# Turns of a partly filled second token block on TensorE: the whole block, or only the rows present

## The chip, the cores and the metric

One core of a Trainium2 chip runs the whole program. The metric is the device time of one execution in microseconds (us).

## The reference

One encoder block over 1024 tokens of width 1024, in float32: a modulated RMS norm, a combined input projection, eight latent-attention heads and four differential-attention heads, an output projection, and then a top-4-of-32 expert feed-forward layer, followed by a final norm. What matters here is the expert layer:

```python
logits = (t @ w_router + b_router)
top_val, top_idx = lax.top_k(logits, TOP_K)
top_w = jax.nn.softmax(top_val, axis=-1)
# for each expert e, over the tokens that chose it:
act = clamped_swiglu(xb @ w_gate_up[e] + b_gate_up[e])   # 1024 -> 2 x 1024 -> 1024
y = act @ w_down[e] + b_down[e]
# out[token] += y * weight of the token for e
```

## The kernel before

Attention comes first and leaves the normalised rows of x in DRAM (`x_hat`), the running sum (`x_acc`), a table of the tokens of each expert, and the experts ordered by how many tokens they have. The expert stage (lines 1149 to 1566) then makes one **pass** per expert, in that order. `RANK_CAP` (line 34) gives the rows a pass handles: 184, 176, 168, 164, 160, 160, 156, 152, 152, 148, 144, 144, 140, 140, 136, 136, 136 for the first 17 (**wide passes**), and 128 for the others (**narrow passes**). `blocks_of(n)` (line 1184) cuts the rows of a wide pass into a full block of 128 and a second block of n - 128.

- SyncE loads each expert's weights in six pieces of 2 MB (lines 1212 to 1223), each as soon as TensorE is through with that piece for the expert before.
- GpSimd gathers the token rows into `xg[:, b, :]`, block b on the partitions and 1024 columns wide (line 1244), for the next pass as soon as the present ones have been turned, and scatters the results with an add (line 1249). Ahead of the first gather it fills the second block of `xg` with zeros (line 1258) and waits for the fill.
- TensorE turns `xg` so that the width lies on the partitions: `turn_x` (line 1296), four groups g of 256 columns, each of two 128-column pieces kk and of both blocks, so that turns of the full and of the second block alternate. In a wide pass groups 0 to 2 of the next expert are turned in one run between the gate/up products and the down products, and group 3 after the second down product.
- TensorE then forms the gate and up products with 128 weight columns stationary and the n tokens moving (line 1327), 256 products a pass in two halves of 128, and the down products in the same way (line 1345, 64 products a pass). VectorE and ScalarE apply bias, clamp and sigmoid and write `actT` and `yT`.
- `yT` holds the result with the width on the partitions and the tokens in the columns. `turn_y` (line 1304) turns it back, in two halves of four 128-row pieces: first the four of the full block into bank 6, then the four of the second block into bank 7. ScalarE copies each bank into `y` with the token's weight (line 1437), rows present only. The first half is turned behind the sixth down product, the second half behind the first gate/up product of the next pass. VectorE fills `yT` with zeros once, ahead of the first pass (line 1503).

A turn is `pe.transpose(out, in_, identity)`: `in_` is loaded as the stationary operand (LDWEIGHTS, PEld in the profile), the identity streams as the moving operand. Narrow passes have no second block and turn only x and the activations. The order of TensorE's work is written out by hand in `one_pass` (line 1315) and `narrow_pass` (line 1362).

Of the kernel before, what the change touches and what calls it, by code (L numbers as in the profile page):

```python
# [13 lines left out]
P = 128  # L14
# [43 lines left out]
def carve(arena, at, *shape):  # L58

    n = int(np.prod(shape))  # L60
    view = arena[:, at:at + n]
    if len(shape) == 2:
        view = view.rearrange("p (a b) -> p a b", a=shape[0])
    elif len(shape) == 3:
        view = view.rearrange("p (a b c) -> p a b c", a=shape[0], b=shape[1])
    return view, at + n
# [76 lines left out]
def hybrid_block(nc, x, c, positions, w_ada, b_ada, g_norm1, w_in, g_q_norm, w_uq, g_kv_norm, w_ukv,  # L143
# [17 lines left out]
    with ExitStack() as ctx:  # L161
# [5 lines left out]
        bank = [scores[:, b * 512:(b + 1) * 512] for b in range(4)]  # L167
# [4 lines left out]
        ident, at = carve(arena, at, P)  # L172
# [84 lines left out]
        s_cst, s_rows, s_pos, s_lamld, s_brow = map(sem, ("s_cst", "s_rows", "s_pos", "s_lamld", "s_brow"))  # L257
# [510 lines left out]
        def pass_value(eng, i, col, hi):  # L768
            at_ = prow[0:1, col, bass.ds(i, 1)] if not isinstance(i, int) else prow[0:1, col, i:i + 1]
            return eng.value_load(at_, min_val=0, max_val=hi)  # L770
# [15 lines left out]
        with nc.Block() as block:  # L786
# [47 lines left out]
            def _(pe):  # L834
# [26 lines left out]
                for kind, i, u, g0 in steps:  # L861
                    kb = i + 1
                    if kind == "S":
                        n = u
                        _, u = unit_of(n)
                        if n % 16 == 0:
                            pe.wait_ge(s_q[i % 2], 32 * (i // 2 + 1))
# [282 lines left out]
        xg, at = carve(arena, at, 2, D)  # L1150
        xT, at = carve(arena, at, KD, CAP)
        actT, at = carve(arena, at, KD, CAP)
        yT, at = carve(arena, at, KD, CAP)
# [30 lines left out]
        def blocks_of(n):  # L1184

            return ((0, P),) if n <= P else ((0, P), (1, n - P))

        def gathered(i):

            return 16 * (i + 1 + min(i + 1, NWIDE)) if isinstance(i, int) else i * 16 + 16 * (1 + NWIDE)  # L1190
# [3 lines left out]
        def loaded(i):  # L1194

            return 16 * (i // 2 + 1)

        def n_more(eng):
            eng.wait_ge(s_prow, 2)
            return eng.value_load(prow[0:1, 2, 0:1], min_val=1, max_val=NPASS_ROWS - NE - 2)  # L1200

        with nc.Block() as block:
# [35 lines left out]
            @block.gpsimd  # L1238
            def _(pool):
                def rows_of(i, at_, par):  # L1240
                    r0 = pass_value(pool, i, 1, NE * EROWS - CAP)
                    pool.dma_start(idx[:, at_], table[bass.ds(r0, CAP), :].rearrange("(b p) w -> p b w", p=P)).then_inc(s_ix[par], 16)

                def gather(at_, n):
                    for b, rows_ in blocks_of(n):
                        pool.indirect_dma_start(xg[0:rows_, b, :], None, x_hat,  # L1246
                                                bass.IndirectOffsetOnAxis(ap=idx[0:rows_, at_, b, 0:1], axis=0)).then_inc(s_gx, 16)

                def scatter(i, at_, n):
                    pool.wait_ge(s_ye, i * 4 + 4)  # L1250
                    pool.sem_inc(s_go, 1)
                    for b, rows_ in blocks_of(n):
                        pool.indirect_dma_start(x_acc, bass.IndirectOffsetOnAxis(ap=idx[0:rows_, at_, b, 0:1], axis=0),  # L1253
                                                y[0:rows_, b, :], None, compute_op=ALU.add).then_inc(s_sc, 16)

                rows_of(0, 0, 0)
                rows_of(1, 1, 1)
                pool.memset(xg[:, 1, :], 0.0).then_inc(s_cst, 1)
                pool.wait_ge(s_ix[0], 16)
                pool.wait_ge(s_cst, 9)  # L1260
                gather(0, RANK_CAP[0])
                for r in range(NMAIN):

                    if r + 2 == NE:
                        pool.wait_ge(s_prow, 2)
                    rows_of(r + 2, r + 2, r % 2)
                    pool.wait_ge(s_tr, r * 4 + 4)
                    pool.wait_ge(s_ix[(r + 1) % 2], loaded(r + 1))
                    gather(r + 1, RANK_CAP[r + 1])
                    if r:  # L1270
                        if r >= 2:
                            pool.wait_ge(s_sc, gathered(r - 2))
                        scatter(r - 1, r - 1, RANK_CAP[r - 1])
                pool.wait_ge(s_sc, gathered(NMAIN - 2))
                scatter(NMAIN - 1, NMAIN - 1, RANK_CAP[NMAIN - 1])
                pool.wait_ge(s_sc, gathered(NMAIN - 1))

                more = n_more(pool)
                with pool.Fori(0, more) as l:
                    i = l + NMAIN  # L1280
                    pool.wait_ge(s_tr, i * 4 + 4)
                    pool.wait_ge(s_ix[HERE], l * 16 + loaded(NMAIN))
                    pool.wait_ge(s_ix[NEXT], l * 16 + loaded(NMAIN + 1))
                    pool.sem_inc(s_go, 1)
                    gather(NMAIN + 1, P)
                    scatter(i, NMAIN, P)
                    pool.wait_ge(s_sc, gathered(i))
                    pool.wait_ge(s_gx, gathered(i + 1))
                    rows_of(i + 1, NMAIN, HERE)
                    rows_of(i + 2, NMAIN + 1, NEXT)  # L1290
                pool.wait_ge(s_ix[HERE], more * 16 + loaded(NMAIN))
                pool.wait_ge(s_ix[NEXT], more * 16 + loaded(NMAIN + 1))

            @block.tensor
            def _(pe):
                def turn_x(g, n):

                    for kk in range(2):
                        for b, _ in blocks_of(n):
                            m = pe.transpose(bank[g][:, (2 * kk + b) * P:(2 * kk + b + 1) * P],  # L1300
                                             xg[:, b, (2 * g + kk) * P:(2 * g + kk + 1) * P], ident)
                    m.then_inc(s_tr, 1)

                def turn_y(i, half, n):

                    pe.wait_ge(s_yev, i * 8 + 4 * half + 4)
                    for b, _ in blocks_of(n):
                        if not isinstance(i, int) or i or half:
                            pe.wait_ge(s_ye, i * 4 + 2 * half + b - 1)
                        for k in range(4):  # L1310
                            m = pe.transpose(bank[6 + b][:, k * P:(k + 1) * P],
                                             yT[:, 4 * half + k, b * P:(b + 1) * P], ident)
                        m.then_inc(s_ytr, 2 // len(blocks_of(n)))

                def one_pass(i, n, n_before, n_next):
# [17 lines left out]
                    for g in range(3):  # L1333
                        pe.wait_ge(s_gev, i * 8 + g + 5)
                        turn_x(g, n_next)
                    for m_ in range(KD):
                        if m_ % MP == 0:
                            pe.wait_ge(s_wd[NJ + m_ // MP], i * 16 + 16)
                        if not first or m_ >= 2:
                            pe.wait_ge(s_yev, i * 8 + m_ - 1)  # L1340
                        lo = (m_ % MP) * P
                        for k in range(KD):
                            if m_ == 0:
                                pe.wait_ge(s_actd, i * 8 + k + 1)
                            m = pe.matmul(bank[4 + m_ % 2][:, 0:n], w_slot[NJ + m_ // MP][:, k, lo:lo + P],  # L1345
                                          actT[:, k, 0:n], start=(k == 0), stop=(k == KD - 1))
                        m.then_inc(s_yt, 1)
                        if m_ == 1:
                            pe.wait_ge(s_gev, i * 8 + 8)
                            turn_x(3, n_next)  # L1350
                        if m_ == 5:
                            turn_y(i, 0, n)
# [9 lines left out]
                def narrow_pass(i, n_before):  # L1362
# [14 lines left out]
                    for g in range(3):  # L1377
                        pe.wait_ge(s_gev, i * 8 + 2 * g + 2)
                        turn_x(g, P)
# [23 lines left out]
                for h in range(2):  # L1403
                    m = pe.matmul(bank[4 + h][:, :], ones, ysum[:, h, :], start=True, stop=True)
# [72 lines left out]
            def _(v):  # L1477
# [22 lines left out]
                v.wait_ge(s_gt1T, 2)  # L1500
                for h in range(2):
                    v.tensor_copy(gt2b[:, h * 512:(h + 1) * 512], bank[4 + h][:, :]).then_inc(s_gt1ev, 1)
                v.memset(yT, 0.0)
                v.wait_ge(s_gt1ev, 4)
                v.wait_ge(s_be, 16)
                assert link.done == LATE
# [136 lines left out]
```

## Time and profile before

| what | value |
|---|---|
| median of 3 runs | 2566.0 us (2561.34 to 2571.85) |
| profiled execution | 2564.23 us |
| its span, first to last instruction | 2562.2 us |
| granted TensorE clock, mean over the span | 0.967 |
| TensorE busy, whole span | 2395.8 us (94%) |
| DMA | 547.54 MB, 214 GB/s over the span |

The profile names engines PE (TensorE matmul), PEld (TensorE weight load), DVE (VectorE), ACT (ScalarE), POOL (GpSimd) and SP (SyncE). A form such as "64\*128 64x256" is a stationary operand on 64 partitions with 128 columns, and a moving operand on 64 partitions with 256 columns. The granted clock is the share of 2.4 GHz. The wide passes run from 948 to about 1862 us, the narrow ones to about 2530 us, then comes the final norm.

### The profile page before, as it was taken

The page shows a single profiled execution, that of the slowest core. Times are in us where ns is not written, and L with a number is a line of the kernel's source. Part 1 is how long each engine was busy: PE and PEld are TensorE (multiplying, and loading weights), DVE is VectorE, ACT ScalarE, POOL GpSimd, SP SyncE. Part 2 cuts the span into 40 slices and gives each one's busy share as a digit, 9 for nine tenths or more (in the row PEclk, how much of TensorE's full clock was granted, in tenths as well). Part 3 has the DMA queues.
Part 4 walks back from the last instruction along what each step waited for, and adds up shares of the span by engine and source line. Part 5 has one row for each costly group of instructions (what it writes and reads, how often), then busy time and mean ns, then how long its engine had stood idle before and what let it go on. Part 6 is the DMA issues. An engine that isn't in the chain of part 4 may idle for free. (4 is left out here: it accounts for less than half of the span.)

```text
span 2562.2 us, 32964 instructions
## 1 busy us (share of the span) xinstructions
PE 2395.8 (94%) x12248; PEld 1721.5 (67%) x12248; DVE 939.4 (37%) x2591; ACT 481.7 (19%) x1237; POOL 224.6 (9%) x268
## 2 busy tenths in 40 slices
PE   5999998988999859999999999999999999999993
PEld 2555555556666539999999999999944444444441
DVE  2555555566666522222222222222222222222222
ACT  1121213233333211111111111111111111111112
POOL 0000000000000010010011010111010101010001
PEclk9999997899999969999999999999999999999996
DMA  9222223111100058677777788878899999999984
GB/s 342 78 71 84 70 85 120 35 63 44 36 17 19 26 195 289 224 251 253 252 253 261 249 269 273 287 265 291 295 332 350 343 348 351 350 345 348 349 286 147
DMA packets 276421, 547.54 MB, mean 214 GB/s; under 512 B 11518, under 2 KB 45908, under 8 KB 274364
## 3 DMA queue, kind: packets, MB, share of 16 engines
q1 hardware_dynamic: 263180, 508.05, 56.0%
q0 software_dynamic: 13104, 37.64, 6.1%
q8 instruction: 89, 1.46, 0.2%
q14 instruction: 48, 0.39, 0.0%
HBM read 506.48 MB, written 39.17 MB: 213 GB/s over the span
## 5 line engine op out<-in xcount | busy, mean ns | idle before, releaser
L1327 PE MATMUL scores<-arena 128*128 128x136 f32 (+10 forms) x4352 | 574.8, 293 | 0.0
L1327 PEld LDWEIGHTS scores<-arena 128*128 128x128 f32 x4352 | 571.4, 196 | 0.0
L1368 PE MATMUL scores<-arena 128*128 128x512 f32 x960 | 420.5, 591 | 0.0
L1368 PEld LDWEIGHTS scores<-arena 128*128 128x128 f32 x960 | 179.1, 189 | 215.9 <-issue 215.9
L1345 PE MATMUL bank<-arena 128*128 128x136 f32 (+10 forms) x2176 | 291.4, 292 | 0.0
L1345 PEld LDWEIGHTS bank<-arena 128*128 128x128 f32 x2176 | 285.1, 189 | 0.0
L1388 PE MATMUL bank<-arena 128*128 128x512 f32 x480 | 215.2, 595 | 8.0 <-ACT arena L1452 8.0
L1543 DVE TENSOR_SCALAR arena<-scores,arena 128x136 f32<-128x136 f32 (+10 forms) x136 | 51.2, 376 | 401.0 <-PE scores L1327 401.0
L511 PE MATMUL scores<-arena 128*128 128x512 f32 (+2 forms) x512 | 185.8, 523 | 3.1 <-ACT arena L578 3.1
L1388 PEld LDWEIGHTS bank<-arena 128*128 128x128 f32 x480 | 87.6, 190 | 105.1 <-issue 89.9
L511 PEld LDWEIGHTS scores<-arena 128*128 128x128 f32 x512 | 97.4, 192 | 86.0 <-issue 57.8
L1443 ACT ACTIVATE arena<-arena 128x136 f32<-128x136 f32 (+10 forms) x136 | 45.0, 331 | 584.2 <-DVE arena L1543 584.2
L1513 DVE TENSOR_TENSOR arena<-scores,arena 128x512 f32<-128x512 f32 x60 | 41.5, 691 | 298.4 <-PE scores L1368 298.4
L1556 DVE TENSOR_SCALAR arena<-bank,arena 128x136 f32<-128x136 f32 (+10 forms) x136 | 59.3, 436 | 249.2 <-PE bank L1345 249.2
L958 ACT ACTIVATE arena<-scores,arena 128x128 f32<-128x128 f32 (+7 forms) x128 | 94.8, 740 | 231.8 <-DVE arena L1022 229.7
L1253 POOL DMA_INDIRECT x_acc<-arena x49 | 76.9, 1570 | 571.8 <-issue 471.6
L1246 POOL DMA_INDIRECT arena<-x_hat,arena x50 | 48.5, 970 | 866.0 <-PE scores L1300 845.9
L1426 ACT ACTIVATE arena<-scores,arena 128x128 f32<-128x128 f32 (+11 forms) x264 | 101.7, 470 | 114.6 <-PE scores L1300 114.6
L1458 ACT ACTIVATE arena<-arena 128x256 f32<-128x256 f32 x60 | 25.0, 417 | 499.2 <-DVE arena L1515 499.2
L918 PE MATMUL bank<-arena 128*128 128x512 f32 x256 | 116.6, 608 | 2.1 <-issue 1.3
L1022 DVE TENSOR_REDUCE arena<-scores 128x1 f32<-128x128 f32 (+7 forms) x128 | 97.0, 758 | 4.4
L890 PEld LDWEIGHTS bank<-arena 128*128 128x128 f32 x432 | 51.5, 146 | 64.9 <-DVE arena L1032 42.2
(262 smaller groups left out, 2271.0 us busy)
## 6 DMA issues: line engine op xcount, KB each, us to landing
arena<-in_w_gate_up_dram SPq DMA_DIRECT2D x128, 2048.0 KB, 9.1
arena<-in_w_down_dram SPq DMA_DIRECT2D x64, 2048.0 KB, 9.0
arena<-in_w_ada_dram SPq DMA_DIRECT2D x33, 512.0 KB, 3.8
arena<-in_b_gate_up_dram SPq DMA_DIRECT2D x15, 1024.0 KB, 9.8
arena<-in_x_dram SPq DMA_DIRECT2D x17, 512.0 KB, 4.2
arena<-in_w_ada_dram SPq DMA_DIRECT2D x4, 2048.0 KB, 16.2
arena<-in_b_down_dram SPq DMA_DIRECT2D x15, 512.0 KB, 12.3
arena<-in_w_in_dram SPq DMA_DIRECT2D x3, 2048.0 KB, 21.8
```

Source lines behind the costliest of these rows:

```text
L511: m = pe.matmul(bank[b][:, 0:n], hT[:, k, :], win[:, k, lo:lo + n], start=(k == 0), stop=(k == KD - 1))
L890: m = pe.transpose(b[:, (k - g) * P:(k - g + 1) * P], exps_of(n, k * P, (k + 1) * P), ident)
L918: m = pe.matmul(b[:, :], oT[:, k, :], wout[:, k, h * 512:(h + 1) * 512], start=(k == 0), stop=(k == KD - 1))
L958: act.activation(exps_of(n, 0, kw), scores_of(n, 0, kw), ACT.Exp, bias=nmax[:, n % 8:n % 8 + 1], scale=1.0, accum_out=sums[:, n % 8:n % 8 ...
L1022: v.tensor_reduce(nmax[:, n % 8:n % 8 + 1], scores_of(n, 0, kw), AX_X, ALU.max, negate=True).then_inc(s_max, 1)
L1253: pool.indirect_dma_start(x_acc, bass.IndirectOffsetOnAxis(ap=idx[0:rows_, at_, b, 0:1], axis=0), y[0:rows_, b, :], None, compute_op=ALU.a ...
L1327: m = pe.matmul(bank[j % 4][:, half * 256:half * 256 + n], w_slot[j // JP][:, k, lo:lo + 255:2], xT[:, k, 0:n], start=(k == 0), stop=(k == ...
L1345: m = pe.matmul(bank[4 + m_ % 2][:, 0:n], w_slot[NJ + m_ // MP][:, k, lo:lo + P], actT[:, k, 0:n], start=(k == 0), stop=(k == KD - 1))
L1368: m = pe.matmul(bank[q][:, :], xT[:, k, 0:P], w_slot[q][:, k, :], start=(k == 0), stop=(k == KD - 1))
L1388: m = pe.matmul(bank[4 + q][:, :], actT[:, k, 0:P], w_slot[NJ + q][:, k, :], start=(k == 0), stop=(k == KD - 1))
L1426: m = act.activation(xT[:, k, 0:n], bank[g][:, kk * CAP:kk * CAP + n], ACT.Identity, bias=sh2[:, k:k + 1], scale=a2[:, k:k + 1])
L1556: v.tensor_scalar(yT[:, m_, 0:n], bank[4 + m_ % 2][:, 0:n], bc[:, 2, m_:m_ + 1], gt2[:, m_:m_ + 1], ALU.add, ALU.mult).then_inc(s_yev, 1)
```

## The change

In `turn_x` the turns of the second block read only its `rows_` partitions, with the identity cut to `rows_` by `rows_`, and write `rows_` columns. In `turn_y` the turns of the second block read only its `rows_` columns of `yT` and write `rows_` partitions. For the full block `rows_` is 128, as before. The two fills with zeros, and GpSimd's wait for its own, are left out.

```diff
@@ -1255,9 +1255,7 @@
                 rows_of(0, 0, 0)
                 rows_of(1, 1, 1)
-                pool.memset(xg[:, 1, :], 0.0).then_inc(s_cst, 1)
                 pool.wait_ge(s_ix[0], 16)
-                pool.wait_ge(s_cst, 9)
                 gather(0, RANK_CAP[0])
@@ -1296,20 +1294,20 @@
                 def turn_x(g, n):
 
                     for kk in range(2):
-                        for b, _ in blocks_of(n):
-                            m = pe.transpose(bank[g][:, (2 * kk + b) * P:(2 * kk + b + 1) * P],
-                                             xg[:, b, (2 * g + kk) * P:(2 * g + kk + 1) * P], ident)
+                        for b, rows_ in blocks_of(n):
+                            m = pe.transpose(bank[g][:, (2 * kk + b) * P:(2 * kk + b) * P + rows_],
+                                             xg[0:rows_, b, (2 * g + kk) * P:(2 * g + kk + 1) * P], ident[0:rows_, 0:rows_])
                     m.then_inc(s_tr, 1)
 
                 def turn_y(i, half, n):
 
                     pe.wait_ge(s_yev, i * 8 + 4 * half + 4)
-                    for b, _ in blocks_of(n):
+                    for b, rows_ in blocks_of(n):
                         if not isinstance(i, int) or i or half:
                             pe.wait_ge(s_ye, i * 4 + 2 * half + b - 1)
                         for k in range(4):
-                            m = pe.transpose(bank[6 + b][:, k * P:(k + 1) * P],
-                                             yT[:, 4 * half + k, b * P:(b + 1) * P], ident)
+                            m = pe.transpose(bank[6 + b][0:rows_, k * P:(k + 1) * P],
+                                             yT[:, 4 * half + k, b * P:b * P + rows_], ident)
                         m.then_inc(s_ytr, 2 // len(blocks_of(n)))
@@ -1500,7 +1498,6 @@
                     v.tensor_copy(gt2b[:, h * 512:(h + 1) * 512], bank[4 + h][:, :]).then_inc(s_gt1ev, 1)
-                v.memset(yT, 0.0)
                 v.wait_ge(s_gt1ev, 4)
```

## Rows read from the trace of the kernel before

**Rows 1.** The page: the span in 40 slices, TensorE's busy tenths and granted clock.

```profile
PE   5999998988999859999999999999999999999993
...
PEclk9999997899999969999999999999999999999996
```

**Rows 2.** Groups on PE, 948 to 1862 us: busy, mean ns, idle before.

```profile
L1345 PE MATMUL bank<-arena 128*128 128x136 f32 (+10 forms) x2176 | 291.4, 292 | 0.0
L1300 PE MATMUL scores<-arena 128*128 128x128 f32 x280 | 38.0, 281 | 7.9 <-DMA arena<-x_hat,arena 7.9
L1311 PE MATMUL bank<-arena 128*128 128x128 f32 x264 | 34.2, 273 | 0.0
```

**Rows 3.** Groups on PE, 1871 to 2520 us.

```profile
L1388 PE MATMUL bank<-arena 128*128 128x512 f32 x480 | 215.2, 595 | 8.0 <-ACT arena L1452 8.0
```

**Rows 4.** Timeline of weight loads (PEld), two stretches of one wide pass: start, length.

```profile
1391.43 1.36 PEld L1300 LDWEIGHTS scores<-arena 128*128 128x128 f32 x12
1392.76 0.43 PEld L1345 LDWEIGHTS bank<-arena 128*128 128x128 f32 x3
...
1405.61 0.92 PEld L1311 LDWEIGHTS bank<-arena 128*128 128x128 f32 x8
1406.50 0.30 PEld L1345 LDWEIGHTS bank<-arena 128*128 128x128 f32 x2
```

**Rows 5.** Timeline of GpSimd, VectorE and TensorE around the two fills.

```profile
933.36 0.97 POOL L1258 MEMSET arena<- 128x1024 f32 x1
939.33 1.04 POOL L1246 DMA_INDIRECT arena<-x_hat,arena  x1 [5.01 <-DMA arena<-table]
...
941.91 1.76 DVE L1503 MEMSET arena<- 128x2048 f32 x1 [0.38 <-issue]
...
948.09 3.65 PE L1300 MATMUL scores<-arena 128*128 128x128 f32 x16 [7.88 <-DMA arena<-x_hat,arena]
```

**Rows 6.** Groups on PE by form, whole span.

```profile
L1345 PE MATMUL bank<-arena 128*128 128x136 f32 x384 | 46.1, 278 | 0.0
...
L1345 PE MATMUL bank<-arena 128*128 128x184 f32 x128 | 20.5, 318 | 0.0
```

**Rows 7.** Timeline of PE: a first turn behind a wait.

```profile
522.86 0.33 PE L890 MATMUL bank<-arena 128*128 128x128 f32 x1 [0.48 <-DVE arena L1032]
```

**Rows 8.** Timeline of PEld: from turns to a matmul on 96 rows.

```profile
547.92 0.25 PEld L847 LDWEIGHTS bank<-arena 128*128 128x128 f32 x2
548.14 0.19 PEld L873 LDWEIGHTS scores<-arena 96*128 96x128 f32 x1
```

**Rows 9.** Timeline of PEld: from turns to matmuls on 64 rows.

```profile
576.16 0.25 PEld L847 LDWEIGHTS bank<-arena 128*128 128x128 f32 x2
576.57 0.30 PEld L878 LDWEIGHTS scores<-arena 64*128 64x128 f32 x4 [0.17 <-issue]
```

**Rows 10.** Timeline of PEld, then PE: from 64 rows back to 128.

```profile
467.54 0.29 PEld L878 LDWEIGHTS scores<-arena 64*128 64x128 f32 x2
468.17 0.20 PEld L890 LDWEIGHTS bank<-arena 128*128 128x128 f32 x2 [0.33 <-issue]
...
467.54 0.70 PE L878 MATMUL scores<-arena 64*128 64x256 f32 x2
```

**Rows 11.** Windows (us, PE, PEld, DVE, ACT, POOL busy, clock, DMA), and PEld's timeline.

```profile
943.20:953.30 10.10, 5.21 (x22) 5.25 (x23) 0.65 (x2) 4.07 (x9) 0.99 (x1) 0.50 0.77 263
...
948.05 3.28 PEld L1300 LDWEIGHTS scores<-arena 128*128 128x128 f32 x16 [9.13 <-issue]
```

**Rows 12.** Groups on PE: turns with 96 and with 128 stationary columns.

```profile
L566 PE MATMUL bank<-arena 128*96 128x128 f32 x64 | 8.3, 273 | 0.0
L558 PE MATMUL scores<-arena 128*128 128x128 f32 x64 | 8.3, 272 | 0.0
```

**Rows 13.** Windows in the attention stage, columns as in rows 11.

```profile
465.20:468.60 3.40, 1.65 (x10) 1.25 (x11) 3.02 (x12) 1.47 (x6) 0.55 (x1) 1.00 0.82 275
468.70:472.10 3.40, 3.28 (x15) 2.09 (x14) 2.80 (x11) 1.69 (x6) 0.00 (x0) 0.51 0.78 263
```

## The prediction

> **What bounds the kernel now.** I began with the page. Through the expert stage, slices 16 to 39, TensorE is busy nine tenths or more of every slice, at the full clock [rows 1]; over the span it is 94%, and no other engine comes near. Busy TensorE is not a TensorE without gaps, so next come its groups in the part of the expert stage that the change touches, the 17 wide passes from 948 to 1862 us. In 914 us it idles once, 7.9 us at the start, waiting for the first gather; after that no group has idle time before it, neither the products nor the turns of x (L1300) and of y (L1311) [rows 2]. The narrow passes behind them show 8.0 us of waits in 15 passes, all for a ScalarE copy, and none for a weight load [rows 3]. So each microsecond that TensorE gains or loses in a turn goes to the end of the kernel one for one, and nothing later gives it back. The third view is the timeline of one pass: twelve turns of x from 1391.43 to 1392.76 and eight turns of y from 1405.61 to 1406.50, 0.11 us each, with the load of each next stationary block hidden under the matmul before it [rows 4].
>
> **What the change touches.** An expert with 128 + r rows has r rows in its second block: 56, 48, 40, 36, 32, 32, 28, 24, 24, 20, 16, 16, 12, 12, 8, 8, 8, together 420, on average 24.7. Of 16 turns of x per wide expert, 8 are of that block: 17 x 8 = 136. They alternate with the turns of the full block. Of 16 turns of y, 8 are of that block, four in a row behind four full ones, twice per expert: 34 groups, 136 turns.
>
> **Fills.** GpSimd's fill takes 0.97 us and ends at 934.33, but GpSimd then stands 5.01 us until the table rows land. VectorE's fill takes 1.76 us and ends at 943.67, while TensorE waits for the gather until 948.09 [rows 5]. Both lie under the same wait for DMA. I cost them at nothing. If the fills slowed those transfers, the most that can come back is their own length, 0 to 2.7 us; nothing could be lost.
>
> **Turns of x, what they save.** Stationary is the 128-column piece of xg, now on r partitions; moving is the identity, now r columns. A matmul's time follows its moving columns: 318 ns at 184, 278 ns at 136, so 0.83 ns a column [rows 6]. The stream of 128 columns, 0.107 us, becomes 0.007 to 0.047, on average 0.02. The stationary block still has 128 columns. Behind a wait, where nothing hides the load, a turn takes 0.33 us from issue to end [rows 7] instead of the usual 0.27 (the mean of L1311 [rows 2]), so a turn's load is worth 0.06. With loads hidden, a short turn would take 0.06 instead of 0.11: 136 x 0.05 = 6.8 us saved.
>
> **Turns of x, what they cost.** That holds only if the load of the next block still runs ahead. The attention stage has both cases. Behind turns on 128 rows, the load of a matmul on 96 rows begins 0.11 us after the last turn's load, as usual (at 548.14, with the last but one at 547.92 and the last, a beat later, at 548.03) [rows 8]. The load of a matmul on 64 rows behind the same turns begins 0.30 us after it (576.16, 576.27, then 576.57) [rows 9]: that last turn began to stream at 576.38 and was through at 576.48, so the load began 0.09 us after the array was empty. On the way back, two parts of 256 columns (0.213 each) stream from 467.65, when the second of the two loads begins (467.54 plus 0.11), to 468.08, and the load for 128 rows begins at 468.17, again 0.09 later [rows 10]. Our second block has at most 56 rows, so the nearest row is the one on 64, and I take its price. Of 32 rows or fewer, which 13 of the 17 experts would have, the trace shows no case in a running stream; from 0 to the price on 64 is open there. The Trainium skill, "TensorEngine Tiling (Array Packing)", Tiling Modes, says that changing the tiling mode, not just the tile, drains TensorE. By that rule, the trace agrees: 0.09 us of empty array and then a bare load each way.
>
> A pair of turns, full and short, now takes 2 x 0.11 = 0.22 us. After the change: stream 0.107, empty 0.09, load 0.06, stream 0.02, empty 0.09, load 0.06 = 0.43, so 0.21 more. 136 x 0.21 = 28.6 us. The first eight pairs run at half clock, where a turn takes 0.21 (sixteen loads from 948.05 in 3.28 us, granted clock 0.50) [rows 11]; double price there adds 1.7. A run of turns of x that ends in a short one is followed by an ordinary float32 matmul, whose bare load is 0.11 (the two loads of 0.18 end at 467.83, so the second began at 467.65) [rows 10], not 0.06: 33 such ends x 0.05 = 1.7.
>
> **Turns of y.** Here the stationary block is a piece of yT, now r columns wide, and the moving operand stays the 128-column identity. Turns with 96 stationary columns take 8.3 us for 64, and turns with 128 the same [rows 12]: the stream sets the beat, and nothing is saved. The array's columns would be grouped in place of its rows; no row shows such a change in a running stream. Ends of the range: 0 (free), or the price of a change of row group: in, 0.09 plus a small load (25 of 128 columns of 0.06, 0.01); out, 0.09 plus a bare ordinary load of 0.11: 0.30 per group. 34 x 0.30 = 10.2 us. I take the second, as it is a change of the same kind; only its axis differs.
>
> **Sum.** 28.6 + 1.7 + 1.7 + 10.2 = 42.2 us. The profiled execution took 2564.23 us, 2562.2 of them span; the median of the three runs is 2566.0, 1.8 above it. 2566 + 42 = 2608 us, 1.6% slower. Something over 0.5% (13 us) is about what a measurement of this kernel can tell from no change.
>
> **Rivals.**
> 1. Only the row groups cost, the columns do not: 2566 + 32 = 2598 us. For it: no row shows a column change. Against: nothing either.
> 2. The y turns get dearer still. An ordinary float32 matmul stands in the trace as two parts (L1345: 2176 for 17 x 64 products [rows 2]), a turn as one (L1311: 264 for 33 groups of eight). If a turn of narrow columns were run in two parts of 128 columns, 136 x 0.11 = 15 us would come on top: 2623 us. The Trainium skill (same page, Restrictions and Gotchas) has column tiling and transpose mode exclude each other for float32; no run here shows such a turn yet.
> 3. Not slower: the loads for r rows are pulled ahead as those for 96 rows are. The place is each boundary between a full and a short turn. The pair falls from 0.22 to 0.17 us, 6.8 us in all, y unchanged: 2559 us, within 0.5%. It decides as soon as the way from the end of one stream to the start of the next is under 0.045 us (0.107 + 0.02 + 2 x 0.045 = 0.22); the trace has next to nothing for 96 rows and 0.15 to 0.20 for 64. Blocks of at most 56 rows would have to behave unlike those of 64.
> 4. Both operands set a turn's time, and a short one costs only its own r columns: 136 x 2 turns x (0.107 - 0.02) = 24 us saved, 2542 us. The equal times at 96 and 128 columns [rows 12] speak against it.
> 5. The clock falls. In the attention stage a stretch in which TensorE was busy 1.65 of 3.40 us is followed by 3.4 us at 0.51 of the clock, its lower level [rows 13]. If the emptied array in the twelve-turn runs led to one such stretch per pass, half of 3.4 us, 16 times, would be 27 us on top of the forecast: 2635 us. Against it: matmuls without a gap on both sides of each run.
>
> **How the numbers follow.** Forecast 0.60; rival 1 0.14; rival 2 0.10; rival 3 0.08; rival 4 0.02; rival 5 0.06. Slower by over 0.5%: 0.60 + 0.14 + 0.10 + 0.06 = 0.90, less 0.02 for smaller costs than any I listed, 0.88; within 0.5%: 0.09; faster: 0.03. The range takes in the forecast, rival 1 below and rival 2 above, with 4 us for the runs' own spread: 2594 to 2627, some 84% of the chance. The unknown price on 32 rows lies in it: 13 of 17 experts at two thirds of the price would take some 8 us off.
>
> **What would show it.** In the changed profile, the groups of L1300 and L1311 split into forms. Right: between a full and a short turn of x the loads stand 0.26 us apart, the twelve turns of a pass take 2.6 us instead of 1.33, idle time of the weight load appears at L1300 and L1311 with nothing released, and the L1327 and L1345 forms keep their means. A pass on 152 columns grows by about 2.4 us. Rival 1: eight y turns still in 0.89 us. Rival 2: the short forms of L1311 appear 272 times. Rival 3: twelve turns in about 1.0 us. Rival 5: a half clock between 954 and 1880. I am wrong if the twelve turns of a pass take less than 1.4 us, or if TensorE shows waits in the wide passes that swallow the loss.

## The result, and the profile after

The changed kernel takes 2598.99 us (median of 6 runs, 2596.14 to 2601.13), against 2567.14 us before (6 runs, 2560.72 to 2572.06): ratio 1.0129, 95% interval 1.0113 to 1.0146, 31.9 us slower. The forecast was 2608 and the range 2594 to 2627. The direction was right, and so was the mechanism of the turns of x; one term of the sum, the turns of y, was not there at all.

From the page after: the span, the busy times (share of the span, number of instructions) and the granted clock in 40 slices:

```profile
span 2596.9 us, 32961 instructions
...
PE 2432.0 (94%) x12248; PEld 1731.2 (67%) x12248; DVE 937.7 (36%) x2590; ACT 485.5 (19%) x1237; POOL 223.4 (9%) x267
...
PEclk8999997889999869999999999999999999999997
```

Little on the page tells what happened; in slices 16 to 39 the clock is full, as in rows 1. TensorE's busy share is 94% as before, and its busy time has risen by 36.2 us for less work: a matmul that waits for its stationary block counts as busy. The reader has to go down to the turns. Groups on PE in the wide passes, which now run from 951.7 to 1896.5 us, and the one group that waits in the narrow passes:

```profile
L1325 PE MATMUL scores<-arena 128*128 128x136 f32 (+10 forms) x4352 | 575.8, 294 | 0.0
L1343 PE MATMUL bank<-arena 128*128 128x136 f32 (+10 forms) x2176 | 294.7, 294 | 0.0
L1298 PE MATMUL scores<-arena 128*128 128x128 f32 (+11 forms) x280 | 61.8, 283 | 6.5 <-DMA arena<-x_hat,arena 6.5
L1309 PE MATMUL bank<-arena 128*128 128x128 f32 (+11 forms) x264 | 34.2, 273 | 0.0
```

```profile
L1386 PE MATMUL bank<-arena 128*128 128x512 f32 x480 | 215.2, 595 | 8.0 <-ACT arena L1450 8.0
```

The gate/up products before, whose line rows 2 does not have:

```profile
L1327 PE MATMUL scores<-arena 128*128 128x136 f32 (+10 forms) x4352 | 574.8, 293 | 0.0
```

The products keep their means of 293 ns and 292 ns [rows 2] to within 2 ns. L1309, the turns of y, stands at 34.2 us as L1311 did. L1298, the turns of x, has gone from 38.0 to 61.8 us. The narrow passes have the same 8.0 us of waits as in rows 3. The 3.3 us more of the down products (L1343) belong to the turns of x too: the 32 products behind a run of these count 4.41 us, those behind turns of y 4.31 (see the turns of x alone, below). So the whole loss should sit in the turns of x, and the length of the wide stage says how much it is, free of what the stages ahead of it did. It goes from the first turn of x to the first product of a narrow pass; after, then before:

```profile
951.76 5.56 PE L1298 MATMUL scores<-arena 128*128 128x128 f32 x16 [6.55 <-DMA arena<-x_hat,arena]
957.25 4.94 PE L1325 MATMUL scores<-arena 128*128 128x184 f32 x18
...
1896.55 4.03 PE L1366 MATMUL scores<-arena 128*128 128x512 f32 x9
```

```profile
951.53 3.76 PE L1327 MATMUL scores<-arena 128*128 128x184 f32 x17
...
1861.64 7.04 PE L1368 MATMUL scores<-arena 128*128 128x512 f32 x16
```

After: 1896.55 - 951.76 = 944.79 us. Before, with 948.09 from rows 5: 1861.64 - 948.09 = 913.55 us. The stage is 31.2 us longer. The narrow passes behind it take 642.1 us in both, from their first gate/up product to their last.

Now the weight loads one by one, at the head and the tail of a run of twelve turns of x (the expert with 152 rows, 24 in the second block; start and length in us, idle time of PEld in brackets):

```profile
1411.08 0.14 PEld L1298 LDWEIGHTS scores<-arena 128*128 128x128 f32 x1
...
1411.41 0.13 PEld L1298 LDWEIGHTS scores<-arena 24*128 24x128 f32 x1 [0.19 <-issue]
...
1411.58 0.14 PEld L1298 LDWEIGHTS scores<-arena 128*128 128x128 f32 x1
...
1411.84 0.13 PEld L1298 LDWEIGHTS scores<-arena 24*128 24x128 f32 x1
...
1413.55 0.13 PEld L1298 LDWEIGHTS scores<-arena 24*128 24x128 f32 x1
1413.71 0.30 PEld L1343 LDWEIGHTS bank<-arena 128*128 128x128 f32 x2
```

Full, short, full, short. From the load of a full turn to the load of the short one behind it: 1411.58 to 1411.84, 0.26 us; from short to full: 1411.41 to 1411.58, 0.17. A pair takes 0.43 us, as forecast (0.107 + 0.09 + 0.06 + 0.02 + 0.09 + 0.06), where two turns took 0.22. From its first load to the ordinary load behind it the run takes 1413.71 - 1411.08 = 2.63 us, against 1.33 in rows 4. The turns of y of the same expert, eight loads and the ordinary one behind them:

```profile
1427.03 0.88 PEld L1309 LDWEIGHTS bank<-arena 128*128 128x128 f32 x8
1427.92 0.43 PEld L1343 LDWEIGHTS bank<-arena 128*128 128x128 f32 x3
```

Eight loads in 0.89 us, exactly rows 4, though the last four are 24 columns wide. No gap stands at the change from 128 to 24 columns, nor on the way back.

The forms give the same picture for every size, mean ns behind the comma (PE first, then PEld):

```profile
L1309 PE MATMUL bank<-arena 128*128 128x128 f32 x136 | 20.4, 272 | 0.0
...
L1298 PE MATMUL scores<-arena 8*128 8x8 f32 x24 | 5.4, 223 | 0.0
...
L1298 PE MATMUL scores<-arena 24*128 24x24 f32 x16 | 3.8, 237 | 0.0
...
L1309 PE MATMUL bank<-arena 128*8 128x128 f32 x24 | 3.6, 273 | 0.0
```

```profile
L1298 PEld LDWEIGHTS scores<-arena 128*128 128x128 f32 x264 | 34.8, 141 | 20.0 <-issue 16.0
...
L1298 PEld LDWEIGHTS scores<-arena 8*128 8x128 f32 x24 | 3.2, 133 | 3.2 <-issue 1.1
...
L1309 PEld LDWEIGHTS bank<-arena 128*8 128x8 f32 x24 | 2.1, 87 | 0.4
```

A short turn of x has less to stream (223 ns with 8 columns, 237 with 24, against 272 for a full turn of y), but its load from 8 partitions takes 133 ns, nearly the 141 from 128. Fewer columns do shorten a load: 87 ns for the 8 columns of a short turn of y. The Trainium skill, "TensorE: Matmul & The Clock Gate", section on LDWEIGHTS (loading the stationary operand), says that a load from 32 partitions takes as long as one from 128; the trace agrees within 8 ns. A turn of y keeps its 273 ns even with 8 stationary columns.

### The profile page after: what moved, and what is told of

Its sections match the earlier page's. It is cut to its first block and busy times, and to the rows that moved or that the text cites. A ratio compares the mean times of both kernels' runs of the same rounds, so it can differ in the third digit from the quotient of the medians.

```text
span 2596.9 us, 32961 instructions
## 1 busy us (share of the span) xinstructions
PE 2432.0 (94%) x12248; PEld 1731.2 (67%) x12248; DVE 937.7 (36%) x2590; ACT 485.5 (19%) x1237; POOL 223.4 (9%) x267
## 5 line engine op out<-in xcount | busy, mean ns | idle before, releaser
L1343 PE MATMUL bank<-arena 128*128 128x136 f32 (+10 forms) x2176 | 294.7, 294 | 0.0
L1343 PEld LDWEIGHTS bank<-arena 128*128 128x128 f32 x2176 | 284.9, 189 | 1.3
## 6 DMA issues: line engine op xcount, KB each, us to landing
arena<-in_w_ada_dram SPq DMA_DIRECT2D x4, 2048.0 KB, 15.7
```

## The experiments

The measure beside the ratio is the length of the wide stage, read in every profile from the same two rows as above (913.55 us before, 944.79 after). The clock comes up somewhere in its first ten microseconds; between kernels with the same turns of x that moment differs by up to 2 us, which is worth 1 us of the stage. Whole runs of one kernel spread over 5 to 18 us. Each stage length is that of one profiled execution.

**Turns of y alone.** Against the kernel before:

```diff
-                    for b, _ in blocks_of(n):
+                    for b, rows_ in blocks_of(n):
...
-                            m = pe.transpose(bank[6 + b][:, k * P:(k + 1) * P],
-                                             yT[:, 4 * half + k, b * P:(b + 1) * P], ident)
+                            m = pe.transpose(bank[6 + b][0:rows_, k * P:(k + 1) * P],
+                                             yT[:, 4 * half + k, b * P:b * P + rows_], ident)
```

> Only the turns of y are narrowed; the turns of x take the whole second block again, and both fills stand. The forecast's theory (a change of column group drains the array too): 34 groups x 0.30 = 10.2 us, ratio to before 1.004, eight turns of y from first load to next ordinary load in 1.2 us. Theory that columns are free: 0 us, ratio 1.000, eight turns in 0.89 us with the next ordinary load at its usual beat, and loads of 0.09 to 0.11 us that shorten nothing.

Measured: ratio 1.0007 (0.9991 to 1.0023), wide stage 912.49 us. Eight loads of turns of y, then the ordinary one:

```profile
1403.57 0.88 PEld L1311 LDWEIGHTS bank<-arena 128*128 128x128 f32 x8
1404.46 0.69 PEld L1345 LDWEIGHTS bank<-arena 128*128 128x128 f32 x5
```

0.89 us again. The forecast's 10.2 us for y is refuted, and neither the loads nor the stage show a gain.

**Turns of x alone.** The other half of the diff, with y and both fills as before.

> Only the turns of x are narrowed; y and both fills as before. Theory that all of the loss comes from changes of row group in x: 1.0125 (+32 us), the same as the whole change, twelve turns of a pass in 2.5 us. If the loss came from y or from the fills, this one would be within 0.5% of before.

Measured: ratio 1.0119 (1.0097 to 1.0140), wide stage 944.54 us. This is the whole loss. On PE, twelve turns of x up to the next product, and eight turns of y up to theirs:

```profile
1410.24 2.57 PE L1300 MATMUL scores<-arena 128*128 128x128 f32 x12
1412.75 4.41 PE L1345 MATMUL bank<-arena 128*128 128x152 f32 x32
...
1426.18 1.04 PE L1311 MATMUL bank<-arena 128*128 128x128 f32 x8
1427.06 4.31 PE L1345 MATMUL bank<-arena 128*128 128x152 f32 x32
```

2.51 us for the twelve, 0.88 for the eight: the two kinds side by side in one pass.

**64 rows against 65.** The second block's turns of x take a fixed number of rows; the added rows are left over from the fill or from an earlier expert, and the columns that they become are not read. The two kernels differ in one digit:

```diff
-                        for b, _ in blocks_of(n):
-                            m = pe.transpose(bank[g][:, (2 * kk + b) * P:(2 * kk + b + 1) * P],
-                                             xg[:, b, (2 * g + kk) * P:(2 * g + kk + 1) * P], ident)
+                        for b, rows_ in blocks_of(n):
+                            rows_ = 64 if b else rows_
+                            m = pe.transpose(bank[g][:, (2 * kk + b) * P:(2 * kk + b) * P + rows_],
+                                             xg[0:rows_, b, (2 * g + kk) * P:(2 * g + kk + 1) * P], ident[0:rows_, 0:rows_])
```

> The second block's turns of x always take 64 rows and 64 moving columns, whatever the expert has; y and the fills as before. Theory (row groups drain): per pair 0.107 + 0.09 + 0.06 + 0.053 + 0.09 + 0.06 = 0.46 us against 0.22, so 136 x 0.24 = 33 us plus 33 ends x 0.05 and 2 to 3 us at half clock: ratio about 1.014 to 1.015. Rival (short streams or the use of few partitions cost in themselves, by how few they are): clearly less than the 1.0125 of the change, as the blocks here are longer than all of its blocks.

> As the one on 64 rows, with one row and one moving column more: 65. Theory (the array changes its row grouping at 64 rows or fewer, not above): no empty array; the load of 128 columns (0.055 us) hides under a full turn's stream, and a pair takes 0.107 + 0.06 = 0.17 us instead of 0.22, so 136 x 0.05 = 6 to 7 us are saved: ratio 0.9975, twelve turns in 1.0 us. Rival (anything short of 128 rows drains or costs): within 0.2% of the one on 64 rows, 1.014.

Measured on 64: ratio 1.0135 (1.0106 to 1.0164), wide stage 948.85 us. Measured on 65: ratio 0.9989 (0.9973 to 1.0006), wide stage 908.69 us. Twelve turns and the next product, on 64 and then on 65:

```profile
1404.62 2.79 PE L1301 MATMUL scores<-arena 128*128 128x128 f32 x12
1407.34 4.41 PE L1346 MATMUL bank<-arena 128*128 128x152 f32 x32
```

```profile
1389.47 1.20 PE L1301 MATMUL scores<-arena 128*128 128x128 f32 x12
1390.50 4.36 PE L1346 MATMUL bank<-arena 128*128 128x152 f32 x32
1394.70 0.50 PE L1301 MATMUL scores<-arena 128*128 128x128 f32 x4
```

2.72 us against 1.03. One row more on every second block is 40 us less in the stage. Few partitions or short streams cannot be what costs; the step lies between 64 and 65. The digit adds a moving column along with the row, so the two runs alone do not say which of them counts. Other rows of the kernel before do. The gap also stands behind a stream of 256 columns on 64 rows [rows 10]. And streams of a single column on blocks of 128 rows leave none between the loads, seven loads in 0.86 us (the 0.24 in brackets lies ahead of the first):

```profile
98.44 0.86 PEld L544 LDWEIGHTS bank<-arena 128*128 128x128 f32 x7 [0.24 <-issue]
...
98.44 0.95 PE L544 MATMUL bank<-arena 128*128 128x1 f32 x8
```

So it is the rows of the stationary block. On 64 the stage lost 35.3 us, where the expectation comes to some 37. By whole runs the gain on 65 could not be told from none. The stage gained 4.9 us where 6 to 7 were expected. The run on 65 also ends in a short turn, whose stream is too short to hide the ordinary load of 0.11 us behind it: the 32 products behind the run take 4.20 us (1390.50 to 1394.70), and 4.15 in the last version below, where a run ends in a full turn. 33 times 0.05 us is 1.7. The expectation had left that out.

**96 rows.** The same edit with 96.

> The second block's turns of x always take 96 rows and 96 moving columns. Theory (beat of a short turn is its stream, with no empty array): a pair takes 0.11 + 0.08 to 0.085 = 0.19 us, twelve turns in about 1.16 us, 3 to 4 us saved in all. Had 65 rows been a lucky case, pairs here would stand at 0.22 or above.

Measured once, 2567.19 us, which tells nothing against the medians; the stage is 910.42 us, 3.1 less than before. Twelve turns in 1.18 us:

```profile
1393.24 1.35 PE L1301 MATMUL scores<-arena 128*128 128x128 f32 x12
1394.42 4.33 PE L1346 MATMUL bank<-arena 128*128 128x152 f32 x32
```

So on 96 rows, as on 65, no gap stands at the change, and a short turn costs about what its stream takes.

**Half the changes.** The changed kernel with the loops swapped:

```diff
-                    for kk in range(2):
-                        for b, rows_ in blocks_of(n):
+                    for b, rows_ in blocks_of(n):
+                        for kk in range(2):
```

> The changed kernel with the two loops of a group of turns of x swapped, so that a group is full, full, short, short instead of full, short, full, short: two changes of row group instead of four. Theory (the price hangs on the number of changes): a group of four takes 0.11 + 0.107 + 0.09 + 0.06 + 0.06 + 0.02 + 0.09 + 0.06 = 0.60 us instead of 0.86, so 68 groups x 0.26 = 17 to 18 us come back: ratio to before about 1.0055, twelve turns in 1.75 us. Rival (the price hangs on the short turns themselves, or on reading few partitions): still 1.012.

Measured: ratio 1.0058 (1.0037 to 1.0079), wide stage 926.32 us, 18.5 us less than the change. Loads of one run:

```profile
1401.26 0.27 PEld L1298 LDWEIGHTS scores<-arena 128*128 128x128 f32 x2
1401.70 0.43 PEld L1298 LDWEIGHTS scores<-arena 24*128 24x128 f32 x4 [0.16 <-issue]
1402.30 0.43 PEld L1298 LDWEIGHTS scores<-arena 24*128 24x128 f32 x4 [0.17 <-issue]
1402.90 0.20 PEld L1298 LDWEIGHTS scores<-arena 24*128 24x128 f32 x2 [0.17 <-issue]
1403.13 0.30 PEld L1343 LDWEIGHTS bank<-arena 128*128 128x128 f32 x2
```

Behind the first two full turns each row holds a group of short, short, full, full, and the rows begin 0.60 us apart (1401.70 to 1402.30), as expected, where two pairs took 0.86. The gap that PEld shows where full gives way to short (0.16 or 0.17 us) stands three times in twelve turns instead of six, and the run takes 1.87 us from first load to ordinary load instead of 2.63. The price hangs on the changes, not on the short turns.

**The fills.** The changed kernel with both fills and GpSimd's wait put back.

> The changed kernel with both fills and GpSimd's wait put back. Theory (the fills lie under the wait for the table rows and the gather): no difference from the change, ratio to before 1.012 to 1.013. Rival (the fills hold up the table read or the gather by up to their length): 1 to 2.7 us more than the change, and from GpSimd's first table read to the first turn 1 us or more above the 15.7 us of the changed kernel; the five profiles with fills so far have 15.0 to 16.7 there.

Measured: ratio 1.0126 (1.0104 to 1.0148), wide stage 944.34 us. GpSimd from its first table read to the first gather, in the changed kernel and then in this one:

```profile
936.09 0.77 POOL L1242 DMA_DIRECT2D arena<-table  x1 [5.81 <-issue]
...
942.57 1.02 POOL L1246 DMA_INDIRECT arena<-x_hat,arena  x1 [4.48 <-DMA arena<-table]
```

```profile
935.02 0.77 POOL L1242 DMA_DIRECT2D arena<-table  x1 [5.81 <-issue]
...
937.01 0.97 POOL L1258 MEMSET arena<- 128x1024 f32 x1
941.01 1.03 POOL L1246 DMA_INDIRECT arena<-x_hat,arena  x1 [3.04 <-DMA arena<-table]
```

6.48 us without the fill, 5.99 with it. To the first turn it is 15.7 us in the changed kernel and 15.0 here. Over all profiles it runs from 15.0 to 16.7 us with full fills and from 15.2 to 15.7 without. The fills cost nothing that these runs can show.

**A version made from the findings.** Against the kernel before: y as in the change and VectorE's fill left out, GpSimd's fill on 65 partitions, and in the turns of x, which read and write `rows_` as in the change,

```diff
+                        for b, rows_ in reversed(blocks_of(n)):
+                            rows_ = P // 2 + 1 if b else rows_
```

> A version made from the findings: turns of x of the second block on 65 rows, the second block ahead of the full one, so that a run ends in a full turn; turns of y on the rows present; VectorE's fill left out, GpSimd's cut to 65 partitions. Theory: pairs of 0.17 us, and the ordinary load behind a run hides again under a full turn (0.05 us at 32 of the 33 ends): 6 us less than before in the wide passes, ratio 0.9977, 1.5 us better there than 65 rows with the full block first. Rival (the order does not matter): the same as that one, some 4.5 us.

Measured: ratio 0.9979 (0.9968 to 0.9991), 2559.18 us against 2564.47, wide stage 1853.18 - 946.87 = 906.31 us, 7.2 less than before and 2.4 less than on 65 rows with the full block first. The two ends of the stage, and the products behind a run between them:

```profile
946.87 2.81 PE L1301 MATMUL scores<-arena 65*128 65x65 f32 x16 [6.52 <-DMA arena<-x_hat,arena]
...
1387.38 4.31 PE L1346 MATMUL bank<-arena 128*128 128x152 f32 x32
1391.53 0.51 PE L1301 MATMUL scores<-arena 65*128 65x65 f32 x4
...
1853.18 7.04 PE L1369 MATMUL scores<-arena 128*128 128x512 f32 x16
```

The 32 products take 4.15 us instead of 4.20, since the ordinary load in front of them hides under a full turn again: 32 x 0.05 = 1.6 of the 2.4 us. The rest is about what the moment of the clock's rise makes: it came 3.2 us after the first turn here and 4.9 on 65 rows, so 0.9 us. Against the kernel before (5.3 us) the same accounts for 1.0 of the 7.2. It is the fastest kernel here, and its interval lies below 1; that the order of the blocks helps rests on the profiles, as the intervals of whole runs overlap with those on 65.

## Why the prediction was right, and where it was wrong

- **Bound.** TensorE had no slack in the wide passes, so the turns' time went to the end one for one: 31.2 us in the stage, 31.9 between the medians. Nothing gave it back.
- **Turns of x.** A change between blocks on 128 rows and blocks on 64 or fewer (the prediction's change of row group) empties the array for 0.09 us and lays the next load bare. The pair came out at 0.43 us as forecast. 128 pairs at full clock x 0.21 = 26.9 us, and 32 ends of runs in front of an ordinary load x 0.05 = 1.6 us. The price taken from blocks on 64 rows holds for those of 8 to 32: from full to short the loads stand 0.26 us apart for 24 rows, as the formula for 64 had it, and the short form's mean falls only by its stream.
- **The first eight pairs** were sized too high: 16 turns took 957.25 - 951.76 = 5.49 us against 951.53 - 948.09 = 3.44 before, 2.1 more, where 1.7 + 1.7 = 3.4 were in the sum. But the half clock also went on further into the first pass, which the sum did not have (window, then busy times, clock at 0.50 and 1.00):

```profile
951.70:961.00 9.30, 9.24 (x28) 6.64 (x29) 0.18 (x1) 4.88 (x9) 2.67 (x3) 0.50 0.88 321
961.00:1000.00 39.00, 39.00 (x249) 38.60 (x248) 10.53 (x30) 2.58 (x8) 0.00 (x0) 1.00 0.91 322
```

  Products ran from 957.25 to 961 at half clock, 3.8 us, against 951.53 to 953.3 before [rows 11], 1.8. Half of the difference, 1.0 us, was lost. Together 26.9 + 1.6 + 2.1 + 1.0 = 31.6, against 31.2 measured. On the time axis of the trace the rise came 7.7 us later than before, 3.7 of them because the stage began later. Counted from the first turn of x, the granted clock rose after 9.3 us, against 5.3 before, and the other profiles sort in the same way: 3.2 to 5.3 us in all those without bare loads (y alone, 65 and 96 rows, short first), 6.4 with half the changes, 8.1 to 9.3 with all of them (x alone, 64 rows, fills back, the change). So the rise comes later where the turns ahead of it stand with gaps; no run was made to part the gaps from anything else.
- **Turns of y: the step that failed.** The prediction carried the price of a change of row group over to a change of columns, "as it is a change of the same kind; only its axis differs", 34 x 0.30 = 10.2 us. It measured 0. Rival 1 (2598 us) is what happened, at 0.14 where the forecast had 0.60. The forecast loss of 42.2 us stands against 31.9, and this term is the difference; the range held because it had taken rival 1 in. The half of the argument that said narrower loads save nothing was right. With 8 to 56 stationary columns the turns ran back to back, each as one part of 273 ns. The Trainium skill, "TensorEngine Tiling (Array Packing)", has under Tiling Modes that a change of tiling mode drains TensorE, and under Restrictions and Gotchas that column tiling and the transpose mode for float32 exclude each other. The trace shows no drain at these changes. Whether the array grouped its columns at all in these turns it does not show: if it did not, there was no change of mode. That stays open.
- **Rival 3** (loads pulled ahead) is what 65 rows do, and rivals 2, 4 and 5 did not occur: 264 parts of y in the window as before, short turns of x no cheaper than their load and turns of y as long as before, and full clock from 961 us to the end of the wide passes.
- **Fills.** Nothing, as forecast.

## What to carry to other kernels

Before a matmul or turn is cut to the rows present, find in the trace how loads stand at the boundary to its neighbours: a block on 64 rows or fewer among blocks on 128 empties the array at each change, 0.09 us and then a bare load, here 0.26 us a pair against the 0.05 that the shorter stream was worth. Round such a block up to 65 rows, or put the short blocks next to each other. Both hold for float32 turns as here; other types were not run. And a price measured along one axis of the array is not evidence for the other; bound it from 0 and give that end its share.

## What had not been expected

One row decides: twelve turns take 2.72 us with blocks of 64 rows and 1.03 us with blocks of 65, 40 us in the wide stage. Four turns with 8 stationary columns each between blocks of 128 columns, in contrast, cost nothing that the trace could show.
